# Eight-core two-layer hybrid trunk: loads, PSUM banks, weight slots, copies and down tiles at the stage seams reordered, and roots and evictions of the recurrence moved within a step

## Chip, cores and metric

The kernel runs on the 8 cores of one Trainium2 chip. Each core computes the same program on its own share of the batch (two context requests and one latent request) and reads its weights from HBM. The metric is the device time in microseconds (us) of the slowest core. A core has TensorE (PE, matmuls; PEld is its weight load), VectorE (DVE), ScalarE (ACT), GpSimd (POOL) and SyncE (SP), which run their own instruction streams and meet at semaphores; 16 DMA engines serve the queues of SP, ACT and POOL.

## What is computed

```python
def trunk_layer(x, cond, h0, p, grid_rows):          # two layers, context and latent tokens
    sh1, sc1, g1, sh2, sc2, g2 = split(silu(cond) @ w_mod + b_mod)
    h = rmsnorm(x, norm1_g) * (1 + sc1) + sh1
    zx, zg, zf, zc, zs, zgate = split(h @ w_in)
    xc = dwconv1d(zx, 4 taps)                         # A: RG-LRU in both directions
    h_f, h_b = rglru(xc, forward), rglru(xc, backward)   # a = exp(-8 r softplus(-lam)),
    y_a = (gelu(zg) * (h_f + h_b)) @ lru_out             # u = sqrt(1 - a*a) * i * xc, scan a*h + u
    y_b = real(fft2(zf)) @ fourier_out                # B
    za, zb = split(zc)                                # C
    y_c = silu(layernorm(dwconv1d(za * sigmoid(zb), 31 taps))) @ conf_out
    y_d = (bs * dwconv1d(cs * xs, 3 taps)) @ sc_out   # D
    x = x + g1 * (sum(sigmoid(zgate + b_gate) * [y_a, y_b, y_c, y_d]) @ w_o)
    uf = dwconv2d_3x3(h2 @ ffn_up)                    # h2: second rmsnorm, modulated
    ff_a, ff_v = split(uf)
    x = x + g2 * ((gelu(ff_a) * ff_v) @ ffn_down)
```

At the end y is the rmsnorm of x, and the context's last states of the recurrence are returned as well.

## The kernel before

A core holds 1536 tokens as three blocks of 512 (b = 0 is the context, 1 and 2 the latent request). Channels lie on the 128 partitions, so x (`XS`) is 8 tiles m of 128 x 1536 float32. A PE group is 128 x 512 in one of 8 PSUM banks. The five engine programs are written out by hand, in one fixed order each; counts of a first pass give the wait values. Weights come in 226 units of 128 x 2048 (float32 in HBM, bf16 in the 8 slots of `WS`), loaded by POOL's queue in the order of `UNITS`; `place_units` (L91) gives each unit the slot that comes free first, among those it may use, and `section` (L1286) issues a unit when PE has passed the slot's old user. A unit that must wait holds up all units behind it.

The stages of a layer:

- **Start** (first layer only, PE from L615, ACT from L875, SP L1403). Eight mod units (shift, scale and gate columns) are multiplied by silu(c); x comes from HBM by blocks on SP's queue (L1406 to L1410). For each block: `square` on ACT, `sums` on PE, `root` (Ln and Exp) on ACT, `scaled` on DVE, `affine` on ACT, which gives `hT`; then PE's zg tiles (L457 in `group`), evicted by ACT's gelu.
- **Recurrence**, steps c = 0 to 7 (a tile of 128 channels each). PE: zx of c+1, a fill, `conv` lru of c (banks 0 to 2), a fill, `recur` of direction 0, a fill, `recur` of direction 1, a fill; other groups take banks 3 to 7 in turn. The fills are listed in `FILL` (L230), four lists for each step: zg, zf, zb and za projections and Fourier steps f1 and f2. ACT: evictions of the fill, xb, `roots` (L823, the square roots of step c-1), the tanh and exp of both directions (`recur`, L828). POOL: `squares` (a*a) of both directions, `product` (L1318). DVE: `zx_evac`, `scan` (L1063: product u, then three scans) of c-1, fills, `total`, `gated` (which frees the lru banks).
- **G**: 32 gate steps (y, gate projection and merge), in the first layer with 40 more mod units.
- **wo**: 24 tiles, second norm. wo units 0 and 1 may use slots 6 and 7 only, 2 and 3 slots 0 to 5. At its start POOL clears `PD` (4 memsets, 2 diagonals), and DVE derives the modulation of later norms (`derive`).
- **ff**: up tiles for j = 0 and 1 (order `UPZ`), then for j = 0 to 21: up of j+2, the 3x3 convolution of j (L722, 56 matmuls). Evictions write `PD`, and 12 SP copies (L1455) for each j shift it into `RF` (in `XS`, and for one part in slots 6 and 7 of `WS`). SP first stores x to HBM (L1446) and waits for all of it.
- **dn** (down): 24 tiles of 22 matmuls (L739), x reloaded by SP, and the sums of the next norm. After the second layer: the final norm and the stores (L1469).

Of the kernel before, what the change touches and what calls it, by code (L numbers as in the profile page):

```python
# [33 lines left out]
def _units():  # L34

    seq = []
    for l in range(DEPTH):
        if l == 0:
            seq += [(0, "mod", u) for u in range(8)]
        seq += [(l, "zg", 0), (l, "zg", 1), (l, "zx", 0), (l, "zg", 2), (l, "zf", 0), (l, "bdx"), (l, "bda"), (l, "zx", 1),  # L40
                (l, "zf", 1), (l, "DC"), (l, "DP"), (l, "DS"), (l, "zx", 2), (l, "zg", 3), (l, "zb", 0), (l, "za", 0), (l, "zx", 3),
# [49 lines left out]
def place_units(tab):  # L91

    free = {s: (-1, None) for s in range(8)}
    for key in UNITS:
        l, kind = key[0], key[1]
        slots = range(8)
# [118 lines left out]
class Seen:  # L215
# [30 lines left out]
def build_program(tab):  # L246
# [18 lines left out]
    with ExitStack() as ctx:  # L265
# [75 lines left out]
        ff_in = [sem("ff_in0"), sem("ff_in1")]  # L341
        bias_in, cp_in, pt_in, par_in, cs_in, x_out, y_out = (sem("bias_in"), sem("cp_in"), sem("pt_in"), sem("par_in"), sem("cs_in"), sem("x_out"),
# [75 lines left out]

        def stores(which):

            return {("n2", 0): 48, ("n1", 1): 48 + 128, ("n2", 1): 96 + 128}[which]


        def pe_program(h):
# [59 lines left out]
            def sums(which, l, b, m, first, last):  # L484
# [3 lines left out]
                w.wait_ge(act_done, at(("sq", which, l, b, m)))  # L488
# [134 lines left out]
            for l in range(DEPTH):  # L623

                banks(0, 5)
                step("zg", l)
                for b in range(3):
# [4 lines left out]
                    if l == 0 and b < 2:  # L632
                        for m in range(8):
                            sums("n1", 0, b + 1, m, m == 0, m == 7)
# [21 lines left out]
                banks(0, 8)  # L656

# [38 lines left out]
                def up(j, b):  # L696
# [3 lines left out]
                    if b == 2:  # L700
                        through((l, "up", j))
                step("ff", l)
# [3 lines left out]
                for j in range(22):  # L706
                    step("up", l, j)
                    if j + 2 < 22:
                        for b in range(3):
                            up(j + 2, b)  # L710
                    w.wait_ge(pool_done, at(("dg", "ff", l, j)))
# [14 lines left out]

                banks(0, 5)
                nx = ("n1", 1) if l == 0 else ("nf", 1)
                for n, (p, m, b) in enumerate(DN):
                    if n % 6 == 0:  # L730
                        step("dn", l, p)
                    us = [weights((l, "dn", p, q)) for q in range(3)]
                    w.wait_ge(dve_done, at(("fact", l, 21, b)))
                    ps = bank(("dn", l, m, b))
                    for k in range(22):
                        if k == 11 and n:
                            sm, sb_ = DN[n - 1][1:]
                            sums(nx[0], nx[1], sb_, sm, sm == 0, sm == 7)
                        ins = h.matmul(ps[:, :], lhsT=us[k // 8][:, 256 * (k % 8) + 128 * (m % 2):256 * (k % 8) + 128 * (m % 2) + 128],  # L739
                                       rhs=ffact[:, k, BLK[b]], start=(k == 0), stop=(k == 21))  # L740
                    ins.then_inc(pe_done, tick("pe", ("dn", l, m, b)))
                    if n % 6 == 5:
                        for q in range(3):
                            through((l, "dn", p, q))
# [5 lines left out]
        def act_program(h):  # L750
# [124 lines left out]
            w.wait_ge(par_in, 48)  # L875
            w.wait_ge(dve_done, at(("lamabs",)))
            act(("lamexp",), small[:, 3, :], small[:, 1, :], AF.Exp)
            for ci in range(2):
                act(("scond",), scond[:, :, ci], pg[:, 8 + 8 * ci:16 + 8 * ci], AF.Silu)
            for m in range(8):  # L880
                square("n1", 0, 0, m)
            root("n1", 0, 0)
# [705 lines left out]
```

## Time and profile before

| | us |
|---|---|
| runs shown | 2783.72 (median), 2787.34, 2468.36 |
| profiled execution | 2473.54 |
| its span, slowest core (all: 2456.0 to 2472.0) | 2472.0 |
| PE, DVE, ACT, POOL busy | 2186.3, 971.3, 950.3, 419.5 |
| chain that ended last: PE, SP's queue, DMA, ACT, issue, DVE | 72%, 7%, 6%, 6%, 4%, 4% |

The page is one execution, taken on the slowest core. A row of the timeline is: start and duration in us, engine, line, operation, out<-in by the program's names, shape and count (xN: several instructions merged), and in brackets the idle time of the engine before it and what ended that. PE's granted clock has two levels, 1.2 and 2.4 GHz, and is shown as 0.5 and 1.0. The DMA share is the mean busy share of the 16 engines; it may pass 1 a little, as packets overlap.

### The profile page before, as it was taken

The page shows a single profiled execution, that of the slowest core. Times are in us where ns is not written, and L with a number is a line of the kernel's source. Part 1 is how long each engine was busy: PE and PEld are TensorE (multiplying, and loading weights), DVE is VectorE, ACT ScalarE, POOL GpSimd, SP SyncE. Part 2 cuts the span into 40 slices and gives each one's busy share as a digit, 9 for nine tenths or more (in the row PEclk, how much of TensorE's full clock was granted, in tenths as well). Part 3 has the DMA queues.
Part 4 walks back from the last instruction along what each step waited for, and adds up shares of the span by engine and source line. Part 5 has one row for each costly group of instructions (what it writes and reads, how often), then busy time and mean ns, then how long its engine had stood idle before and what let it go on. Part 6 is the DMA issues. An engine that isn't in the chain of part 4 may idle for free.

```text
span 2472.0 us, 36091 instructions; the slowest of 8 cores (2456.0 to 2472.0 us)
## 1 busy us (share of the span) xinstructions
PE 2186.3 (88%) x12944; PEld 963.2 (39%) x12944; DVE 971.3 (39%) x1341; ACT 950.3 (38%) x1360; POOL 419.5 (17%) x421
## 2 busy tenths in 40 slices
PE   2487978999998989997998788799999999999797
PEld 1133323444443434443443333244444444444343
DVE  1136574135445422322122656722644442322213
ACT  2556773254222522222145666523622252222211
POOL 1123334111112011110002323500000201111000
PEclk9698978999999999998998899799999999999898
DMA  9253444765876599999443434344352459999922
GB/s 189 65 108 78 75 97 71 157 114 117 193 133 123 146 231 236 228 221 256 127 109 84 86 82 89 74 95 90 76 153 35 120 136 232 228 228 225 259 46 103
DMA packets 117253, 340.61 MB, mean 138 GB/s; under 512 B 21076, under 2 KB 21332, under 8 KB 117080
## 3 DMA queue, kind: packets, MB, share of 16 engines
q1 hardware_dynamic: 84392, 220.78, 34.7%
q0 software_dynamic: 32688, 117.52, 27.7%
q8 instruction: 109, 1.79, 0.3%
q14 instruction: 64, 0.52, 0.1%
HBM read 267.47 MB, written 25.20 MB: 118 GB/s over the span
## 4 chain that ended last, share of the span: by engine, by line
PE 72%; SPq 7%; DMA 6%; ACT 6%; issue 4%; DVE 4%; POOL 0%; DVEq 0%; ACTq 0%; POOLq 0%
PE ps L457 53%; PE ps L739 9%; SPq L1455 6%; PE ps L722 5%; PE ps L506 2%; DMA XS<-PD 2%; DMA XS<-xin 2%; ACT XS L757 1%; DMA WS<-wpack 1%; DVE R L1074 1%; DVE R L981 1%; ACT R L757 1%; PE ps L489 1%; SPq L1416 1%; ACT L757 1%
## 5 line engine op out<-in xcount | busy, mean ns | idle before, releaser
L457 PE MATMUL ps<-hT,WS 128*128 128x512 bf16 x5568 | 1282.6, 386 | 56.8 <-ACT hT L757 30.6
L457 PEld LDWEIGHTS ps<-hT,WS 128*128 128x128 bf16 x5568 | 547.0, 99 | 751.2 <-issue 134.9
L1297 POOL DMA_DIRECT2D WS<-wpack x226 | 124.6, 559 | 1454.3 <-PE ps L457 412.0
L755 ACT ACTIVATE PD<-ps 128x512 bf16<-128x512 f32 x204 | 113.9, 599 | 479.1 <-DMA XS<-PD 194.5
L457 PE MATMUL ps<-R,WS 128*128 128x512 bf16 x1152 | 284.2, 384 | 12.5 <-DMA WS<-wpack 10.8
L995 DVE CAST PD<-ps 128x512 bf16<-128x512 f32 x180 | 117.9, 689 | 429.1 <-DMA XS<-PD 166.9
L757 ACT ACTIVATE TG<-ps,dpl 128x512 f32<-128x512 f32 x192 | 132.0, 687 | 375.9 <-PE ps L457 375.8
L739 PE MATMUL ps<-R,WS 128*128 128x512 bf16 x1056 | 237.5, 381 | 0.0
L722 PE MATMUL ps<-XS,DG 96*32 96x512 bf16 x2156 | 156.6, 408 | 44.3 <-DMA XS<-PD 31.0
L991 DVE SCALAR_TENSOR_TENSOR TG<-TG,ps 128x512 f32<-128x512 f32 x144 | 99.0, 687 | 236.9 <-ACT TG L757 207.5
L457 PEld LDWEIGHTS ps<-R,WS 128*128 128x128 bf16 x1152 | 111.7, 99 | 148.9 <-issue 22.3
L739 PEld LDWEIGHTS ps<-R,WS 128*128 128x128 bf16 x1056 | 103.6, 98 | 126.9 <-issue 3.8
L757 ACT ACTIVATE TG<-ps,ppt 128x512 f32<-128x512 f32 x156 | 105.8, 689 | 109.9 <-PE ps L722 94.2
L755 ACT ACTIVATE PD<-XS 128x512 bf16<-128x512 f32 x72 | 43.0, 625 | 240.4 <-DVE XS L991 193.2
L991 DVE SCALAR_TENSOR_TENSOR R<-ps,ppt,TG 128x512 bf16<-128x512 f32 x132 | 97.5, 750 | 87.5 <-ACT TG L757 53.4
L457 PE MATMUL ps<-PD,WS 128*128 128x512 bf16 x192 | 74.6, 472 | 60.0 <-ACT R L757 19.7
L981 DVE TENSOR_TENSOR R<-R,TG 128x512 bf16<-128x512 bf16 (+1 forms) x160 | 126.1, 791 | 0.0
L722 PEld LDWEIGHTS ps<-XS,DG 96*32 96x32 bf16 x2156 | 67.0, 101 | 129.9 <-issue 80.5
L991 DVE SCALAR_TENSOR_TENSOR XS<-ps,modT,XS 128x512 f32<-128x512 f32 x48 | 36.0, 751 | 186.5 <-PE ps L739 186.5
L1304 POOL TENSOR_TENSOR DG<-ident4t,PT 96x768 bf16<-96x768 bf16 (+3 forms) x76 | 91.8, 1211 | 99.1 <-PE ps L722 98.8
L1316 POOL TENSOR_TENSOR XS<-XS 128x1536 f32<-128x1536 f32 x16 | 53.4, 3336 | 300.6 <-ACT XS L757 300.6
L757 ACT ACTIVATE R<-ps,dpl 128x512 f32<-128x512 f32 x144 | 87.4, 692 | 14.7 <-PE ps L457 14.6
(114 smaller groups left out, 1696.6 us busy)
## 6 DMA issues: line engine op xcount, KB each, us to landing
WS<-wpack POOLq DMA_DIRECT2D x218, 512.0 KB, 9.6
XS<-PD SPq DMA_DIRECT2D x462, 212.8 KB, 8.1
XS<-PD SPq DMA_DIRECT2D x256, 96.4 KB, 2.2
XS<-xD SPq DMA_DIRECT2D x24, 768.0 KB, 9.8
WS<-PD SPq DMA_DIRECT2D x66, 212.8 KB, 8.7
xD<-XS SPq DMA_DIRECT2D x6, 2048.0 KB, 8.8
XS<-XS SPq DMA_DIRECT2D x96, 101.5 KB, 2.2
XS<-PD SPq DMA_DIRECT2D x96, 96.2 KB, 5.9
```

What stands on the lines that cost most here:

```text
L457: ins = h.matmul(out, lhsT=a, rhs=b, start=(i == 0), stop=(i == n - 1))
L722: ins = h.matmul(gview(ps[32 * g:32 * g + 32, :], b), lhsT=dg[0:96, o:o + 32], rhs=src, start=(kr == krs[0]), stop=(kr == krs[-1]))
L739: ins = h.matmul(ps[:, :], lhsT=us[k // 8][:, 256 * (k % 8) + 128 * (m % 2):256 * (k % 8) + 128 * (m % 2) + 128], rhs=ffact[:, k, BLK[b]], ...
L755: ins = h.activation(out=out, in_=in_, func=func, scale=scale)
L757: ins = h.activation(out=out, in_=in_, func=func, bias=bias, scale=scale)
L981: h.tensor_tensor(out=out, in0=in0, in1=in1, op=op).then_inc(dve_done, tick("dve", key, gives))
L991: h.scalar_tensor_tensor(out=out, in0=in0, scalar=scalar, in1=in1, op0=op0, op1=op1).then_inc(dve_done, tick("dve", key, gives))
L995: h.tensor_copy(out=out, in_=in_).then_inc(dve_done, tick("dve", key, gives))
L1297: h.dma_start(out=WS[:, slot, 0:n], in_=wpack[state["next"]][:, 0:n]).then_inc(ws_full[slot], 16)
L1304: h.tensor_tensor(out=dgr.of((name, l, i))[0:K, 0:32 * nq].rearrange("p (a b) -> p a b", b=32), in0=ident4[0:K, 1 if name == "conf" else 0 ...
L1316: h.tensor_tensor(out=sdir[d], in0=adir[d], in1=adir[d], op=ALU.mult).then_inc(pool_done, tick("pool", ("s2", l, c, d)))
L1455: h.dma_start(out=RF[j % 2][g][32 * s:32 * s + 32, :].rearrange("p (t n) -> p t n", t=2)[:, :, 0:1702], in_=PD[32 * g:32 * g + 32, 2 * (j ...
```

## The change

Weights: zg 3 moves ahead of the DFT units in `UNITS`; wo may use all slots. Start: x goes to POOL's queue, between the mod units; DVE squares four of a block's eight tiles; gelus of a block go behind the next block's affines; zg sums move into the middle of a block. Recurrence: `FILL` is dealt anew; roots go to the head of ACT's step; DVE's `scan` is split into `rooted` (u) and `scan` and goes ahead of the fills' evictions; POOL's state copies (`finals`) go ahead of its squares. Seams: after a recurrence the banks start at 3; zg of the second layer has seven banks, and its affines go between gelus; of the copies for j = 0 and 1 ACT issues half; block 2 of x is stored in two parts; at j = 20 and 21 PE begins down tiles 0 to 2; the last block's output is stored in four parts.

```diff
@@ UNITS, place_units, FILL
-(l, "zf", 1), (l, "DC"), (l, "DP"), (l, "DS"), (l, "zx", 2), (l, "zg", 3), (l, "zb", 0), ...
+(l, "zf", 1), (l, "zg", 3), (l, "DC"), (l, "DP"), (l, "DS"), (l, "zx", 2), (l, "zb", 0), ...
-        if kind == "wo" and key[2] < 2:
-            slots = (6, 7)
-        if kind == "up" or (kind == "wo" and key[2] >= 2):
-            slots = range(6)
+        slots = range(6) if kind == "up" else range(8)
-    ([], [("f1", 0), ("f1", 1)], [("f2", 0)], [("f2", 1)]),
-    ([("zg", 6)], [("f1", 2), ("f1", 3)], [("f2", 2)], [("f2", 3)]),
-    ([("zg", 7)], [("zb", 0)], [("zb", 1)], []),
-    ([("za", 0)], [("za", 1)], [], []),
-    ([("zb", 2)], [("zb", 3)], [], []),
-    ([("za", 2)], [("za", 3)], [], []),
+    ([("zg", 6), ("f1", 0)], [("f1", 1)], [("f2", 0)], [("f2", 1)]),
+    ([("zg", 7), ("f1", 2)], [("f1", 3)], [("f2", 2)], [("f2", 3)]),
+    ([("zb", 0)], [("za", 0)], [], []),
+    ([("zb", 1)], [("za", 1)], [], []),
+    ([("zb", 2)], [("za", 2)], [], []),
+    ([("zb", 3)], [("za", 3)], [], []),
@@ PE
-                banks(0, 5)
+                banks(0, 7 if l else 5)
                 step("zg", l)
...
                 banks(0, 8)
+                st["i"] = 3
                 for n, s in enumerate(GSEQ):
...
+                def down(n, k0, k1, bank_no=None):
+                    p, m, b = DN[n]
+                    if k0 == 0:
+                        bank(("dn", l, m, b), bank_no)
+                    for k in range(k0, k1):
+                        ws = weights((l, "dn", p, k // 8))
+                        w.wait_ge(dve_done, at(("fact", l, k, b)))
+                        ins = h.matmul(psr.of(("dn", l, m, b))[:, :], lhsT=ws[...],
+                                       rhs=ffact[:, k, BLK[b]], start=(k == 0), stop=(k == 21))
...
+                    elif j == 20:
+                        down(0, 0, 19, 0)
+                        down(1, 0, 19, 1)
+                        banks(3, 8)
+                        st["i"] = 2
+                    else:
+                        down(2, 0, 20, 2)
                     w.wait_ge(pool_done, at(("dg", "ff", l, j)))
...
+                down(3, 0, 21, 3)
+                down(0, 19, 22)
+                down(1, 19, 22)
+                down(2, 20, 22)
+                down(3, 21, 22)
@@ ACT
                 for c in range(8):
+                    if c:
+                        roots(l, c - 1)
                     fill(l, FILL[c][0])
...
-                    if c:
-                        roots(l, c - 1)
                     fill(l, FILL[c][1])
...
-                for j, b in UPZ:
+                for n, (j, b) in enumerate(UPZ):
                     pada(j, b)
+                    if b == 2:
+                        w.wait_ge(act_done, at(("pada", l, j, 2)))
+                        w.wait_ge(dve_done, at(("padv", l, j, 2)))
+                        w.wait_ge(x_out, stores(("n2", l)))
+                        if j == 1:
+                            w.wait_ge(x_late, 16 * (l + 1))
+                        grid_copies(h, j, (2, 3))
@@ DVE
                     if c < 7:
-                        zx_evac(l, c + 1)
+                        zx_evac(l, c + 1, (0, 1))
+                    if c:
+                        rooted(l, c - 1, 0)
+                    if c < 7:
+                        zx_evac(l, c + 1, (2,))
+                    if c:
+                        scan(l, c - 1, 0)
                     fill(l, FILL[c][0])
                     if c:
-                        scan(l, c - 1, 0)
+                        rooted(l, c - 1, 1)
+                        scan(l, c - 1, 1)
                     fill(l, FILL[c][1])
-                    if c:
-                        scan(l, c - 1, 1)
@@ POOL
+            section("start", upto=(0, "mod", 3))
+            x_load(0)
             section("start", upto=(0, "mod", 7))
             w.wait_ge(dve_done, at(("ident",)))
-            for u in range(8):
-                section("mod", u, upto=(0, "zg", 1))
+            section("mod", 1, upto=(0, "zg", 0))
+            x_load(1)
+            section("mod", 2, upto=(0, "zg", 1))
+            x_load(2)
...
+                    if c:
+                        finals(l, c - 1)
                     squares(l, c, 0)
                     if c:
                         product(l, c - 1)
@@ SP
-                for b in range(3):
+                for b in range(2):
                     w.wait_ge(dve_done, at(("x", "n2", l, b, 7)))
                     h.dma_start(out=xD[2 * l][:, :, BLK[b]], in_=XS[:, :, BLK[b]]).then_inc(x_out, 16)
+                w.wait_ge(dve_done, at(("x", "n2", l, 2, 4)))
+                h.dma_start(out=xD[2 * l][:, 0:5, BLK[2]], in_=XS[:, 0:5, BLK[2]]).then_inc(x_out, 16)
+                w.wait_ge(dve_done, at(("x", "n2", l, 2, 7)))
+                h.dma_start(out=xD[2 * l][:, 5:8, BLK[2]], in_=XS[:, 5:8, BLK[2]]).then_inc(x_late, 16)
...
+                    grid_copies(h, j, range(4) if j >= 2 else (0, 1))
```

## Rows read from the trace of the kernel before

**Rows 1.** The page's first part: busy us (share of the span) and instructions

```profile
PE 2186.3 (88%) x12944; PEld 963.2 (39%) x12944; DVE 971.3 (39%) x1341; ACT 950.3 (38%) x1360; POOL 419.5 (17%) x421
```

**Rows 2.** Windows by stage: us, busy (instructions) by engine, PEclk, DMA share, GB/s

```profile
0.00:110.00 110.00, 32.80 (x216) 13.76 (x216) 21.88 (x70) 47.77 (x72) 10.58 (x22) 0.85 0.69 140
110.00:382.00 272.00, 217.76 (x965) 87.81 (x966) 151.76 (x152) 174.86 (x223) 96.95 (x71) 0.86 0.41 84
...
877.00:1169.00 292.00, 276.95 (x2146) 122.02 (x2147) 87.28 (x126) 77.62 (x127) 39.22 (x38) 0.96 1.04 235
```

**Rows 3.** Timeline, start of the first layer, ACT and PE

```profile
72.83 4.27 ACT L755 ACTIVATE PD<-XS 128x512 bf16<-128x512 f32 x8 [19.02 <-DMA XS<-xin]
...
89.98 8.76 PE L457 MATMUL ps<-hT,WS 128*128 128x512 bf16 x32 [12.16 <-ACT hT L757]
...
110.05 29.69 PE L457 MATMUL ps<-hT,WS 128*128 128x512 bf16 x128 [9.58 <-ACT hT L757]
```

**Rows 4.** DMA queues in 0 to 100 us: packets, MB, share of 16 engines

```profile
q0 software_dynamic: 2448, 8.46, 50.2%
q1 hardware_dynamic: 3696, 6.91, 25.1%
```

**Rows 5.** Timeline, PE in the first recurrence, its larger waits

```profile
179.71 1.01 PE L457 MATMUL ps<-PD,WS 128*128 128x512 bf16 x2 [3.98 <-DVE R L981]
...
203.38 1.07 PE L528 MATMUL ps<-cs128t,R 128*128 128x256 bf16 x4 [4.55 <-ACT XS L755]
...
312.54 4.34 PE L457 MATMUL ps<-PD,WS 128*128 128x512 bf16 x9 [4.16 <-DVE XS L991]
...
381.75 23.46 PE L457 MATMUL ps<-hT,WS 128*128 128x512 bf16 x96 [8.25 <-DVE R L991]
```

**Rows 6.** Timeline, ACT in steps 5 to 7 of the first recurrence

```profile
303.39 1.28 ACT L757 ACT_TABLE_LOAD   x1
...
333.60 1.28 ACT L757 ACT_TABLE_LOAD   x1
334.89 1.57 ACT L757 ACTIVATE XS<-XS,consts 128x1536 f32<-128x1536 f32 x1
...
340.70 1.86 ACT L757 ACTIVATE R<-ps,dpl 128x512 f32<-128x512 f32 x3
...
349.61 1.67 ACT L757 ACTIVATE R<-R,dpl 128x1536 f32<-128x1536 f32 x1
...
358.14 1.28 ACT L757 ACT_TABLE_LOAD   x1
```

**Rows 7.** Timeline, DVE and POOL in step 6 of the first recurrence

```profile
336.64 1.76 DVE L981 TENSOR_TENSOR R<-R,XS 128x1536 f32<-128x1536 f32 x1 [7.99 <-ACT XS L757]
...
341.93 1.73 DVE L981 TENSOR_TENSOR R<-R,TG 128x1536 f32<-128x1536 f32 x1
...
352.09 3.12 POOL L1329 TENSOR_TENSOR R<-R 128x1536 bf16<-128x1536 bf16 x1 [2.01 <-DVE R L981]
```

**Rows 8.** Timeline, wo of the first layer, PE and DVE

```profile
785.89 8.96 PE L457 MATMUL ps<-R,WS 128*128 128x512 bf16 x32 [10.78 <-DMA WS<-wpack]
...
778.44 9.86 DVE L985 TENSOR_SCALAR der<-modT 128x8 f32<-128x8 f32 x1
```

**Rows 9.** Timeline, the start of ff in the first layer, DVE and PE

```profile
856.03 0.69 DVE L995 CAST PD<-ps 128x512 bf16<-128x512 f32 x1 [2.76 <-PE ps L457]
...
877.09 5.57 PE L722 MATMUL ps<-XS,DG 96*32 96x512 bf16 x56 [6.25 <-DMA XS<-PD]
```

**Rows 10.** Timeline, the end of ff in the first layer, PE

```profile
1150.38 5.46 PE L722 MATMUL ps<-XS,DG 96*32 96x512 bf16 x56 [7.80 <-DMA XS<-PD]
...
1162.41 0.61 PE L722 MATMUL ps<-XS,DG 96*32 96x512 bf16 x3 [6.56 <-DMA WS<-PD]
```

**Rows 11.** Timeline, zg of the second layer (PE) and the last stores (SP)

```profile
1308.04 31.46 PE L457 MATMUL ps<-hT,WS 128*128 128x512 bf16 x136 [5.99 <-ACT R L755]
...
2458.78 6.13 SPq L1469 DMA_DIRECT2D yS<-XS  x2
```

More of the change, by code:

```diff
@@ L631, in pe_program @@
                             sums("n1", 1, 2, 7, False, True)
-                    if l == 0 and b < 2:
-                        for m in range(8):
-                            sums("n1", 0, b + 1, m, m == 0, m == 7)
+                        if l == 0 and b < 2 and i == 1:
+                            for m in range(8):
+                                sums("n1", 0, b + 1, m, m == 0, m == 7)
                 through((l, "zg", 0))
@@ L725, in pe_program @@
                 through((l, "R1"))
+                nx = ("n1", 1) if l == 0 else ("nf", 1)
+                step("dn", l, 0)
+                down(3, 0, 21, 3)
[3 more added lines that the diff above has]
+                down(3, 21, 22)
                 banks(0, 5)
-                nx = ("n1", 1) if l == 0 else ("nf", 1)
-                for n, (p, m, b) in enumerate(DN):
+                st["i"] = 4
+                pending = [0, 1, 2, 3]
+                for n in range(4, len(DN)):
                     if n % 6 == 0:
[L731 to L741, printed above, removed]
+                        step("dn", l, n // 6)
+                    down(n, 0, 11)
+                    for i in range(min(2, len(pending))):
+                        sm, sb_ = DN[pending.pop(0)][1:]
+                        sums(nx[0], nx[1], sb_, sm, sm == 0, sm == 7)
+                    down(n, 11, 22)
+                    pending.append(n)
                     if n % 6 == 5:
                         for q in range(3):
-                            through((l, "dn", p, q))
+                            through((l, "dn", n // 6, q))
                 if l:
@@ L875, in act_program @@
             w.wait_ge(par_in, 48)
+            for ci in range(2):
+                act(("scond",), scond[:, :, ci], pg[:, 8 + 8 * ci:16 + 8 * ci], AF.Silu)
             w.wait_ge(dve_done, at(("lamabs",)))
             act(("lamexp",), small[:, 3, :], small[:, 1, :], AF.Exp)
[L878 to L882, printed above, removed]
-            for b in range(3):
+            for b in range(3):
+                for m in range(4):
+                    square("n1", 0, b, m)
+                for m in range(4, 8):
+                    sqr["n1"].take(("n1", 0, b, m))
+                root("n1", 0, b)
                 for m in range(8):
                     affine("n1", 0, b, m)
-                if b < 2:
-                    for m in range(8):
-                        square("n1", 0, b + 1, m)
+                if b:
                     for i in range(4):
-                        evac(("gelu", 0, i, b), ("zg", 0, i, b), act1[:, i, BLK[b]], same, AF.Gelu)
-                    root("n1", 0, b + 1)
+                        evac(("gelu", 0, i, b - 1), ("zg", 0, i, b - 1), act1[:, i, BLK[b - 1]], same, AF.Gelu)
             for l in range(DEPTH):
@@ L897, in act_program @@
                             root("n1", 1, 2)
-                            for m in range(8):
-                                affine("n1", 1, 2, m)
+                        if l and (b, i) in ((0, 2), (0, 3), (1, 0), (1, 1)):
+                            k = 4 * b + i - 2
+                            affine("n1", 1, 2, 2 * k)
+                            affine("n1", 1, 2, 2 * k + 1)
                 if l:
@@ L1068, in scan @@
                 tt(("u", l, c, d), i_, i_, sdir[d], ALU.mult)
-                own()
+            def scan(l, c, d):
+                i_, a_ = ih[(2 * c + d) % 4], adir[d]
+                own(("u", l, c, d))
                 for lo, hi, init in ((0, 256, 0.0), (256, 512, 0.0), (512, 1536, pg[:, 24 + (l * 2 + d) * 8 + c:25 + (l * 2 + d) * 8 + c])):
@@ L1198, in dve_program @@
                     fill(l, FILL[c][3])
-                scan(l, 7, 0)
-                scan(l, 7, 1)
+                for d in range(2):
+                    rooted(l, 7, d)
+                    scan(l, 7, d)
                 total(l, 7)
@@ L1316, in squares, with finals @@
                 h.tensor_tensor(out=sdir[d], in0=adir[d], in1=adir[d], op=ALU.mult).then_inc(pool_done, tick("pool", ("s2", l, c, d)))
-            def product(l, c):
+            def finals(l, c):
                 for d in range(2):
@@ L1325, in product @@
                         pool_done, tick("pool", ("st", l, c)))
+            def product(l, c):
                 w.wait_ge(dve_done, at(("sum", l, c)))
@@ L1373, in pool_program @@
                             zero(("scz", l, i), PD[:, i, :])
+                        finals(l, 7)
                         product(l, 7)
```

72 lines of the change are left out of this document (49 added, 23 removed).

## The prediction, made before the changed kernel ran

> **What bounds the kernel now.** The page's busy line comes first: TensorE (PE) works 2186.3 us of a span of 2472.0, VectorE (DVE) and ScalarE (ACT) 39% each [rows 1]. So at most some 286 us of PE idle can be won, and besides that what PE loses at the lower of its two clocks. Where they lie is read from the windows by stage [rows 2]: of the first 110 us PE is busy 32.8; in a recurrence 217.8 of 272, at a mean granted clock of 0.86; in the gated ConvFFN ("ff") 277 of 292, with the 16 DMA engines at a share of 1.04. The second layer repeats the last two to within 2 us. The projections between them have hardly a gap. Then each gap is opened in the timeline, to see what ended it. The profiled execution took 2473.54 us, 1.5 more than its span; the sum is made against that. The runs shown are 2783.72 (the median), 2787.34 and 2468.36: the profile stands beside the lowest, 310 us under the median, and the forecast is for an execution like it.
>
> **Start.** Block 1 of x lands at 72.8, ACT squares it, and PE begins that block's zg tiles at 90.0, those of block 2 at 110.05 [rows 3]: a block costs 20.1 us of squares, sums, root, affines and gelus that follow one another. Before that the kernel waits for loads: x on SP's queue shares the DMA engines with the weight units on POOL's. In the first 100 us the two queues hold the engines 50.2 and 25.1 us for 8.46 and 6.91 MB [rows 4]. That is 50.2/16 = 3.1 us for one of 16 units and 25.1 x 2.1/6.91 = 7.6 us for one 2.1 MB block of x. The change puts x on POOL's queue in a fixed order: four mod units, x0, four mod units, zg0, x1, zg1, x2. With about 5.5 us until data flows and for the small loads (an estimate), x0 lands at 5.5 + 4 x 3.1 + 7.6 = 25.5, the sixth mod unit, behind which PE's sums stand, at 31.7, x1 at 25.5 + 5 x 3.1 + 7.6 = 48.6, x2 at 59.3. A block's chain from its landing to its tiles was 90.0 - 72.8 = 17.2 us; four of the eight squares (a row of eight took 4.27) go to DVE: 2.1 less, 15.1. Block 0's tiles start at 31.7 + 15.1 = 47. The next ones follow at 20.1 - 2.1 and about 1 less because gelus go behind the affines: 17 each, 64 and 81; x1 and x2 are there in time. 81 instead of 110.05: **-29**. The bounds: nothing later in the chain, -32; and if block 2 can't land before all loads of the stage are through (5.5 + 75.3 = 80.8 us, then 12 us of sums, root and affines), 93: -17. I take -29, as the order of the queue is written in the program.
>
> **Recurrences** (eight steps c in each layer). PE's larger waits [rows 5] are of three kinds. At 179.7 a bank waits for a DVE eviction behind a scan (3.98). At 203.4 a bank waits for ACT, which has two square roots ahead of the evictions (4.55, and a DVE cast right after; both again in c = 3). At 312.5 a convolution-branch eviction stands behind a scan (4.16; again in c = 7). At 381.75 the first xs tile waits for a bank that `gated` of the last step holds (8.25). The second layer has the same ones within 1 us. New order: ACT takes the roots at the head of the step, DVE scans before the evictions of `FILL`, and the fills are dealt so that each step has one ahead of the convolution and one behind it.
>
> What a new step costs is the longest ring through the engines. ACT after the last exp: table load 1.28 and root 1.57 [rows 6]; DVE: product u and three scans, 341.93 - 336.64 = 5.29 for a direction [rows 7], twice, with one zx eviction between (0.7) and one za eviction behind (0.7); PE 0.4; ACT: tanh and exp of both directions, from 340.70 to 351.28 = 10.6 [rows 6], of which 1.2 run before the last bank comes free. 1.28 + 1.57 + 10.58 + 1.4 + 0.4 + 9.4 = 24.6, and with some 0.15 us at each of seven changes of engine 25.6. Before, from table load to table load, 333.60 - 303.39 = 30.2. Steps c = 4 and 5 thus win about 5 each, c = 6 and 7, which were already short (358.14 - 333.60 = 24.5 [rows 6]), lose 1 each: -8, but the unit za 0, now used in step 4, is only issued when POOL has done the squares of step 3: +2. Steps 2 and 3: the 24 zg matmuls that go from c = 4 to earlier fills cover 24 x 0.22 = 5.3 us of waits (136 matmuls take 31.46 us in rows 11), and one `fourier1` less follows another: -7. Step 1: no wait at 179.7, and part of the low clock behind it: -5. The end: the first xs tile takes bank 3, not 0, -8.25, with about 1 for other banks: -7. Together -25 in a layer, **-50**. POOL's `finals` ahead of its squares only let `total` start sooner; that lies off this ring. The bounds: only the end's wait goes, -14; PE waits for nothing but the ring and the clock is full, -72.
>
> **wo in the first layer.** PE waits 10.78 us for the unit wo 0 [rows 8], because it may only use slots 6 and 7. Free slots are found some four units earlier: the load is issued about 25 us before. What is late next: three small DVE operations on `der` that stood 9.86 us, until POOL's memsets and diagonals were through at 788.3 [rows 8]. PE has banks for four tiles (some 7 us) until the first sums need DVE: the first wait moves to about 785 to 788 instead of the end of the first 32 matmuls, 785.9 + 9.0 = 794.9: 7 to 10. **-7.** By this row DVE stands for the whole of POOL's series. The Trainium skill (SBUF — State Buffer, section Who interferes with whom) has it that the one that comes second waits for the other's instruction, not for a series. By that rule the seam would win 10, and the sum would be 3 us lower; the row decides here.
>
> **up and ff.** Half of the copies of j = 0 and 1 go to ACT's queue, and the store of block 2 is split. Before, PE waits 6.25 us for j = 0 [rows 9]. But the copies were released by the DVE eviction that ends at 856.7 [rows 9], not by the store, and that isn't moved. From there the DMA engines are full (share 1.04 in the stage [rows 2]), so the copies land when their bytes and those of the up units are through, whichever queue issues them; only the first issues gain about 1 us. ACT's six issues also delay its own next eviction by some 4 us, which PE's wait hides. **-1** in each layer, **-2**; -8 each if issue was all that held the copies, +3 if ACT's delay isn't hidden.
>
> **Down tiles at the end of ff.** PE waits 7.80 us for the copies of j = 20 and 6.56 for those of j = 21, and then runs 56 matmuls in 5.46 us at the lower clock [rows 10]; in the second layer the same within 1 us. Into the first gap go 38 matmuls (38 x 0.22 = 8.4), into the second 20 (4.4): all 58 vanish from the later stage, 12.8 us. The copies set when these gaps end and don't move. Their inputs are the `fact` of j up to 18 and 19, banks 0 to 2 are free, the units of dn 0 are issued as `up` 16 to 18 free their slots, three turns of j or more ahead. A remaining gap of 2 us costs less clock: 0.2. -13 a layer, **-26**. If a gap that is filled only partly keeps the clock low: -10 each; if the clock stays up: -16.
>
> **Others.** zg of the second layer: PE waits 5.99 us for gelus behind root and affines [rows 11]. With two more banks PE gets to block 2 itself, and there waits for the affines, which now share ACT with gelus: -1.5. The end: two stores of 2 MB, issued 5.5 us apart [rows 11], are bound by the bytes; pairs of rows start earlier, the last waits behind the first: -1.5. The earlier scond and the sums inside block 0's tiles weigh nothing: the start's waits for loads hide them.
>
> **Sum.** 29 + 50 + 7 + 2 + 26 + 1.5 + 1.5 = 117; 2473.5 - 117 = **2356.5**, in its own range 2335 to 2380.
>
> **Rivals.**
> *The steps keep their length:* a step is a ring already, and the roots ahead of the evictions only turn it. For it: DVE and ACT are busy 56% and 64% of a recurrence [rows 2], neither is full, and PE's waits are short. Against it: waits at 179.7 and 203.4 are caused by order. Then only the end's 7 remains: 117 - 36 = 81, 2392.5. Chance 0.18.
> *x comes late on POOL's queue:* -17 instead of -29, 2368.5. For it: all 15 MB now pass one queue; against it: nothing in the order. A rule of the Trainium skill goes the same way (SBUF — State Buffer, section SBUF: two separate sides): descriptors of such loads are written by GpSimd and stop while certain DVE operations run. In the start DVE's operations are short. Chance 0.08.
> *More comes back:* the ring gives 36 a layer and the ff start 7: 117 + 22 + 12 = 151, 2322.5. Chance 0.12.
> *Slower:* in the recurrence ACT waits at the head of a step for the square of direction 1, which stands behind POOL's product (3.12 us, from 352.09 [rows 7]). From the exp's end at 351.28 to the roots' end that is some 11 us. PE covers it with five banks, 8.6 us of tiles. If nothing covers it (banks still held from the step before), 14 steps lose 11 each, 154; without the recurrences' 50 the rest wins 67: 2473.5 - 67 + 154 = 2560. It decides from 67/14 = 4.8 us a step. Against it: the roots were already late in the old order, and evictions behind them now wait less. Chance 0.03.
> *Little change:* steps unchanged, x late, and the down tiles give nothing: 2392.5 + 12 + 26 = 2430.5. Chance 0.04.
>
> **How the numbers follow.** The forecast has 0.55. About 2% (49 us) is what a measurement of this kernel can tell from no change: under 2424 is faster, 0.93; 0.04 within; 0.03 slower. The range reaches from the richer case (2318) past the one with unchanged steps (2400).
>
> **What would show it.** Right: PE's zg of block 2 near 81; no wait of 8 us before xs; sqrt table loads 25 to 26 us apart in steps 4 to 6; no 10.78 before wo; still a DMA wait of about 5 before j = 0, and small ones at j = 20 and 21. Wrong: block 2 later than 93, steps of 30 us, a wait on ACT at the step's head, new waits on weight units in step 4.

## The result and the profile after

The changed kernel took 2359.8 us (median of four runs, 2357.9 to 2366.7); the ratio to the kernel before is 0.9557, 95% interval 0.9545 to 0.957. Two of the three runs shown before (2783.72 and 2787.34) were disturbed and are left out, so the comparison is with some 2470 us, beside which the forecast was made. The profiled execution took 2358.64 us, the forecast was 2356.5, in its range of 2318 to 2400: a gain of 114.9 us from 2473.54 where 117 was worked out. How the gain is made up is another matter, as the stages show.

The page's first part, which answers to [rows 1]: PE is busy for 92% of a span of 2357.1 us. It lost 20 us of busy time, so some 95 of the 115 us were idle time.

```profile
PE 2166.1 (92%) x12944; PEld 960.5 (41%) x12944; DVE 981.4 (42%) x1353; ACT 940.2 (40%) x1345; POOL 434.6 (18%) x424
```

Windows by stage of the changed kernel, slowest core (core 5), as in [rows 2]: the start is 29 us shorter, the first recurrence 245 us instead of 272 at a clock of 0.90 instead of 0.86, ff is as long as it was.

```profile
0.00:81.00 81.00, 29.32 (x217) 13.83 (x218) 29.40 (x82) 35.63 (x54) 13.43 (x25) 0.88 0.92 190
81.00:326.00 245.00, 212.85 (x965) 87.70 (x964) 154.74 (x150) 170.84 (x222) 97.93 (x68) 0.90 0.44 91
...
818.00:1110.00 292.00, 285.20 (x2202) 126.36 (x2202) 86.73 (x125) 77.06 (x127) 39.17 (x38) 0.99 1.04 232
```

Between the starts of the same matmuls in both traces (a step's first convolution matmul, the first conformer convolution, the first and last sum of wo, the first and last ff convolution, the last sum of down) each core's stages can be compared. The medians over the eight cores, after minus before, in us, the range over the cores in brackets:

| stage | first layer | second layer | forecast, each |
|---|---|---|---|
| start, to step 0 | -28.3 [-30.5, -26.9] | | -29 |
| recurrence, steps 0 to 3 | -9.8 | -11.5 | -12 |
| steps 4 to 6 | -10.0 | -8.0 | -7 |
| step 7 and on to the conformer | -7.1 | -6.9 | -6 |
| from there to the first sum of wo | -6.6 [-10.9, -0.2] | 0.0 | -7, 0 |
| wo | +2.6 [1.3, 2.9] | 0.0 | 0 |
| up, to the first ff convolution | +0.7 [-1.2, 2.7] | +0.4 [-0.5, 3.2] | -1 |
| ff | +1.0 [-3.1, 3.6] | -3.3 [-7.8, 3.4] | 0 |
| down | -12.5 | -12.5 | -13 |
| zg of the second layer / the end | -1.7 | +0.9 [-1.6, 4.6] | -1.5 / -1.5 |

They add up to -112.6; the median span fell from 2464.4 to 2351.5. The new `FILL` also moves one projection tile of 24 matmuls, some 5.2 us of PE, out of steps 4 to 6 into steps 0 to 3, so these two rows can't be held against the forecast one by one; their sum can.

Start, timeline of ACT and PE (in [rows 3] block 1 landed at 72.83 and block 2's tiles began at 110.05). Blocks 0 and 1 land at 27.9 and 49.4, the tiles begin at 48.2, 63.5 and 80.9; the forecast had 25.5 and 48.6, and 47, 64 and 81.

```profile
27.89 2.19 ACT L787 ACTIVATE PD<-XS 128x512 bf16<-128x512 f32 x4 [17.62 <-DMA XS<-xin]
...
48.24 5.21 PE L461 MATMUL ps<-hT,WS 128*128 128x512 bf16 x16 [7.17 <-ACT hT L789]
...
49.39 2.19 ACT L787 ACTIVATE PD<-XS 128x512 bf16<-128x512 f32 x4 [1.40 <-DMA XS<-xin]
...
63.47 6.12 PE L461 MATMUL ps<-hT,WS 128*128 128x512 bf16 x16 [4.84 <-ACT hT L789]
...
80.89 9.40 PE L461 MATMUL ps<-hT,WS 128*128 128x512 bf16 x32 [6.12 <-ACT hT L789]
```

First recurrence, PE's larger waits and ACT in steps 4 to 7 (answering to [rows 5] and [rows 6]). The 8.25 us of wait before xs are 0.57, but three waits for evictions that stand behind a scan remain, the first two in steps 2 and 3 (DVE's casts of `fourier1`), the third in step 7 (`za` 3). On ACT the sqrt table is loaded the moment the last exp ends (274.22 + 1.67 = 275.89); before, it came 6.9 us later (349.61 + 1.67 = 351.28, then 358.14). The steps are 27.1 and 26.3 us.

```profile
176.34 2.04 PE L461 MATMUL ps<-PD,WS 128*128 128x512 bf16 x4 [3.88 <-DVE XS L1035]
...
208.54 2.04 PE L461 MATMUL ps<-PD,WS 128*128 128x512 bf16 x4 [2.98 <-DVE XS L1035]
...
274.22 1.67 ACT L789 ACTIVATE R<-R,dpl 128x1536 f32<-128x1536 f32 x1
275.90 1.28 ACT L789 ACT_TABLE_LOAD   x1
...
302.97 1.28 ACT L789 ACT_TABLE_LOAD   x1
...
319.15 4.34 PE L461 MATMUL ps<-PD,WS 128*128 128x512 bf16 x9 [4.64 <-DVE XS L1031]
...
325.93 4.43 PE L461 MATMUL ps<-hT,WS 128*128 128x512 bf16 x10 [0.57 <-ACT R L789]
...
329.30 1.28 ACT L789 ACT_TABLE_LOAD   x1
```

wo of the first layer, POOL, DVE and PE (answering to [rows 8]), and the window behind PE's wait. DVE's `der` operations stand until POOL's series of memsets and diagonals is through (727.17 + 2.92 = 730.1); PE's wait is now 5.07 us, and behind it PE runs for 6 us at a mean clock of 0.53, nearly all of it at the lower level of 1.2 GHz: 3.62 us for eight matmuls.

```profile
721.30 5.92 POOL L1378 MEMSET PD<- 128x1706 bf16 x4
...
722.58 7.54 DVE L1025 TENSOR_SCALAR der<-modT 128x8 f32<-128x8 f32 x1
...
727.17 2.92 POOL L1372 TENSOR_TENSOR DG<-ident4t,PT 96x768 bf16<-96x768 bf16 x2
...
732.54 0.58 PE L496 MATMUL ps<-R,onesb 128*128 128x512 bf16 x1 [5.07 <-ACT R L787]
732.92 3.62 PE L461 MATMUL ps<-R,WS 128*128 128x512 bf16 x8
```

```profile
732.00:738.00 6.00, 5.46 (x14) 2.02 (x15) 2.40 (x4) 2.79 (x5) 0.00 (x0) 0.53 0.01 3
```

Start and end of ff in the first layer, PE (answering to [rows 9] and [rows 10]). The wait for j = 0 is still there, 7.07. Of those for j = 20 and 21 (7.80 and 6.56) 0.26 and 4.37 are left around the 38 and 20 down matmuls, and j = 20's 56 matmuls take 3.21 us, no longer 5.46.

```profile
818.29 5.47 PE L750 MATMUL ps<-XS,DG 96*32 96x512 bf16 x56 [7.07 <-DMA XS<-PD]
...
1084.65 8.38 PE L719 MATMUL ps<-R,WS 128*128 128x512 bf16 x38
1093.28 3.21 PE L750 MATMUL ps<-XS,DG 96*32 96x512 bf16 x56 [0.26 <-DMA XS<-PD]
1096.42 4.49 PE L719 MATMUL ps<-R,WS 128*128 128x512 bf16 x20
1105.28 0.40 PE L750 MATMUL ps<-XS,DG 96*32 96x512 bf16 x3 [4.37 <-DMA WS<-PD]
```

### The profile page after: what moved, and what is told of

It is laid out like the page before. It is cut to its first block, busy times and chain, and to the rows that moved or that the text cites. A ratio compares the mean times of both kernels' runs of the same rounds, so it can differ in the third digit from the quotient of the medians.

```text
span 2357.1 us, 36104 instructions; the slowest of 8 cores (2347.1 to 2357.1 us)
## 1 busy us (share of the span) xinstructions
PE 2166.1 (92%) x12944; PEld 960.5 (41%) x12944; DVE 981.4 (42%) x1353; ACT 940.2 (40%) x1345; POOL 434.6 (18%) x424
## 4 chain that ended last, share of the span: by engine, by line
PE 76%; SPq 5%; ACT 5%; DMA 4%; DVE 4%; issue 4%; ACTq 0%; POOL 0%; DVEq 0%; POOLq 0%
PE ps L461 57%; PE ps L719 8%; PE ps L750 5%; SPq L420 4%; PE ps L513 3%; DMA XS<-PD 2%; DMA WS<-wpack 1%; ACT R L789 1%; PE ps L496 1%; DMA WS<-PD 1%; DVE R L1118 1%; ACT XS L789 1%; ACT hT L789 1%; DVE R L1021 1%; SPq L1493 1%
## 5 line engine op out<-in xcount | busy, mean ns | idle before, releaser
L461 PE MATMUL ps<-hT,WS 128*128 128x512 bf16 x5568 | 1281.5, 386 | 27.1 <-ACT hT L789 22.8
L750 PE MATMUL ps<-XS,DG 96*32 96x512 bf16 x2156 | 150.7, 396 | 25.1 <-DMA XS<-PD 17.8
L461 PE MATMUL ps<-PD,WS 128*128 128x512 bf16 x192 | 67.8, 428 | 61.3 <-ACT R L789 23.5
L1372 POOL TENSOR_TENSOR DG<-ident4t,PT 96x768 bf16<-96x768 bf16 (+3 forms) x76 | 98.5, 1297 | 103.2 <-PE ps L750 102.8
L787 ACT ACTIVATE PD<-XS 128x512 bf16<-128x512 f32 x60 | 36.8, 629 | 184.4 <-DVE XS L1031 165.2
L1031 DVE SCALAR_TENSOR_TENSOR R<-TG,ps 128x512 bf16<-128x512 f32 x48 | 33.0, 687 | 145.1 <-PE ps L461 94.3
```

Source lines behind the costliest of these rows:

```text
L461: ins = h.matmul(out, lhsT=a, rhs=b, start=(i == 0), stop=(i == n - 1))
L750: ins = h.matmul(gview(ps[32 * g:32 * g + 32, :], b), lhsT=dg[0:96, o:o + 32], rhs=src, start=(kr == krs[0]), stop=(kr == krs[-1]))
L787: ins = h.activation(out=out, in_=in_, func=func, scale=scale)
L1031: h.scalar_tensor_tensor(out=out, in0=in0, scalar=scalar, in1=in1, op0=op0, op1=op1).then_inc(dve_done, tick("dve", key, gives))
L1372: h.tensor_tensor(out=dgr.of((name, l, i))[0:K, 0:32 * nq].rearrange("p (a b) -> p a b", b=32), in0=ident4[0:K, 1 if name == "conf" else 0 ...
```

## The experiments

Each starts from the changed kernel, but for `e11_roots_alone`. The stages are compared as in the table, medians over the eight cores; rows are of the slowest core.

**The start: the queue or the chain?** `e1_x_on_sp` gives the loads of x back to SP's queue.

```diff
-            x_load(0) ... x_load(1) ... x_load(2)      # POOL, among the units
+            h.dma_start(out=XS[:, :, BLK[0]], ...)     # SP
+            for b in (1, 2):
+                w.wait_ge(pe_done, at(("mod", 0, 2 * b + 2)))
+                h.dma_start(out=XS[:, :, BLK[b]], ...)
```

> The changed kernel, with the three loads of x back on SP's queue and their old waits (blocks 1 and 2 behind the sums of mod 4 and mod 6); squares on DVE, gelus behind the affines and everything else stay as changed. Theory (the place of x in POOL's queue brings the start's 29 us): PE's zg of block 2 begins at 100 to 107 instead of 80.9, and the run is 19 to 26 us longer than the changed kernel's 2358.6, some 2381. Rival (the shorter chain of squares and gelus brings them): zg of block 2 by 90, the run at most 9 us longer.

Measured: 2382.3 us, ratio 0.9639 (0.962 to 0.9657), as the theory had it; the start is 20.8 us longer on the median core, all else within what cores differ by. Timeline, ACT and PE: blocks 0 and 1 land 11 and 22 us later than in the changed kernel.

```profile
38.77 2.19 ACT L787 ACTIVATE PD<-XS 128x512 bf16<-128x512 f32 x4 [29.18 <-DMA XS<-xin]
...
71.14 2.19 ACT L787 ACTIVATE PD<-XS 128x512 bf16<-128x512 f32 x4 [17.98 <-DMA XS<-xin]
...
100.66 14.69 PE L461 MATMUL ps<-hT,WS 128*128 128x512 bf16 x57 [6.12 <-ACT hT L789]
```

`e10_chain_old` keeps x in POOL's queue and takes the chain back: eight squares on ACT, gelus ahead of the root.

```diff
-                for m in range(4):
+                for m in range(8):
                     square("n1", 0, b, m)
...                                                  # in short; DVE's squares go, too
-                root("n1", 0, b); affines; gelus of b - 1
+                gelus of b - 1; root("n1", 0, b); affines
```

> The changed kernel with the start's chain as before: all eight squares of a block on ACT, gelus ahead of the root; x stays in POOL's queue. Theory (the start won 28.3 us, of which x on POOL's queue is 20.8, so the shorter chain is the other 7.5): PE's zg of block 2 begins at 86 to 90 instead of 80.9, 5 to 9 us lost. Rival (with x early the chain hides behind PE's work): at most 2 us lost.

Measured: profiled execution 2373.97 us; the start is 9.0 us longer [7.9, 11.0], the top of the theory's range, and far from the rival's 2. PE, block 2's tiles:

```profile
90.90 24.30 PE L461 MATMUL ps<-hT,WS 128*128 128x512 bf16 x102 [10.20 <-ACT hT L786]
```

The two parts, 20.8 and 9.0, make up the 28.3 with little overlap; the queue is the larger.

**The recurrences: which of the orders?** `e2_both_orders_old` takes back ACT's and DVE's order, `e3_evict_first` DVE's alone, `e4_old_fill` the table `FILL` with unit zg 3, `e9_bank0` the first bank of xs; `e11_roots_alone` is the kernel before with nothing but ACT's roots moved.

```diff
# e2, ACT (e11 is the reverse, in the kernel before)
-                    if c:
-                        roots(l, c - 1)
                     fill(l, FILL[c][0])
                     ... xb evictions ...
+                    if c:
+                        roots(l, c - 1)
# e2 and e3, DVE, in short
-  zx (0, 1); rooted 0; zx (2,); scan 0; fill 0; rooted 1; scan 1; fill 1; fill 2
+  zx (0, 1, 2); fill 0; rooted 0; scan 0; fill 1; rooted 1; scan 1; fill 2
# e9, PE
-                st["i"] = 3
```

> The changed kernel with both engines' old order in a recurrence: ACT's roots behind the xb evictions, DVE's evictions of FILL ahead of the scans (zx evictions all ahead too). FILL itself, units and banks stay as changed. Theory (the order shortens the ring): steps 4 to 6 are 28 to 30 us again instead of 26 to 27, 10 to 20 us lost in each layer, run near 2390. Rival (FILL, dealt one fill ahead and one behind each convolution, does it): steps 4 to 6 stay at 26 to 27, at most 4 us lost in a layer.

> The changed kernel with DVE's old order alone: evictions of FILL ahead of the scans (u stays apart from its scans), ACT's roots stay at the head of the step. Theory (scans ahead of evictions are part of the gain): 3 to 8 us lost in each layer, run near 2370. Rival (what is won comes from ACT's roots; PE's remaining waits of 3.9, 3.0 and 4.6 us at 176.3, 208.5 and 319.2 stand behind a scan of direction 1): those three waits shrink below 1.5 us and 4 to 9 us are won in each layer, run near 2346.

> The changed kernel with FILL and the place of unit zg 3 as before; the engines' orders stay as changed. Theory (terms of the forecast: 24 zg matmuls as cover and fourier1 dealt apart are worth 7 us in steps 2 and 3, one fill on each side of the convolution most of the rest): 7 to 14 us lost in each layer, run near 2380. Rival (with the engines' new order the place of the fills no longer matters): within 3 us in each layer.

> The changed kernel with the first xs tile behind the recurrence on bank 0 again, instead of bank 3. Theory (banks 0 to 2 are held by the last step's product of the gate, which waits for the scans): PE waits some 8 us ahead of xs and each layer loses 6 to 7 us; run near 2372. Rival (the shorter ring frees banks 0 to 2 in time): at most 2 us lost in a layer.

> The kernel before, with one part of the change alone: ACT's square roots at the head of a step, ahead of the evictions. Theory (the place of the roots is the larger part of what the recurrences win, with any FILL): 8 to 18 us won in each layer in steps 1 to 6, the wait of 8.25 ahead of xs stays; run near 2445 beside 2470 before. Rival (roots and FILL only win together): less than 5 us in each layer.

Measured, in the recurrence of each layer (steps 0 to 3, 4 to 6, 7 and on):

| kernel | first layer | second layer | time, us |
|---|---|---|---|
| both orders old | +9.5 +10.2 +3.3 = +23.0 | +14.9 +10.0 +1.4 = +26.3 | 2410.0, profiled |
| DVE's order old | -0.3 +0.6 -0.7 = -0.5 | -0.8 +0.8 -1.1 = -1.1 | 2357.4, ratio 0.9533 (0.9513 to 0.9553) |
| FILL old | +0.6 +0.6 +2.6 = +3.8 | +1.6 +1.6 +1.0 = +4.2 | 2366.0, ratio 0.9566 (0.9551 to 0.9582) |
| xs on bank 0 | 0 +0.1 +1.1 = +1.2 | +0.1 0 +0.9 = +1.0 | 2365.6 (two runs) |
| roots alone, against the kernel before | -16.1 -7.3 -3.0 = -26.4 | -16.1 -4.7 -2.8 = -23.6 | 2423.1, ratio 0.9814 (0.9771 to 0.9856) |

The roots alone win 50.0 us in the kernel before, more than their theory's 8 to 18 a layer, and about what the whole change wins in the recurrences (26.9 and 26.4). The interval of the ratio reaches over 0.98, so the whole run alone would leave the gain short of a clear 2%; the recurrence is shorter on each of the eight cores, by 23.2 to 27.0 us in the first layer and 20.5 to 26.6 in the second. DVE's scans ahead of its evictions win nothing, against both the theory and the rival of `e3_evict_first`. Both orders together cost 23.0 and 26.3 when taken back, more than that theory's 10 to 20, so in the changed kernel, too, ACT's roots carry nearly all of it (by difference: they were not taken back alone there). The old `FILL` costs 3.8 and 4.2, between its theory's 7 to 14 and its rival's 3; the old bank 1.2 and 1.0, as its rival had it. Timeline of `e11_roots_alone`, ACT and PE: the sqrt load follows the exp at once (303.93 + 1.67 = 305.60), the step is 27.6 us, the bank that waited 3.98 us for an eviction behind a scan [rows 5] waits 1.14, and the 8.63 us ahead of xs are still there.

```profile
185.68 0.59 PE L457 MATMUL ps<-PD,WS 128*128 128x512 bf16 x2 [1.14 <-DVE R L981]
...
303.93 1.67 ACT L757 ACTIVATE R<-R,dpl 128x1536 f32<-128x1536 f32 x1
305.62 1.28 ACT L757 ACT_TABLE_LOAD   x1
...
333.19 1.28 ACT L757 ACT_TABLE_LOAD   x1
...
360.94 19.42 PE L457 MATMUL ps<-hT,WS 128*128 128x512 bf16 x78 [8.63 <-DVE R L991]
```

In `e2_both_orders_old` the waits of the kernel before return beside the new FILL (PE):

```profile
149.05 1.01 PE L461 MATMUL ps<-PD,WS 128*128 128x512 bf16 x2 [3.98 <-DVE R L1021]
...
178.98 1.07 PE L461 MATMUL ps<-PD,WS 128*128 128x512 bf16 x2 [4.55 <-ACT XS L787]
183.17 2.04 PE L461 MATMUL ps<-PD,WS 128*128 128x512 bf16 x4 [3.12 <-DVE XS L1035]
```

In `e9_bank0` PE waits 2.79 us ahead of xs, not 8: with the other parts in place the last product is nearly done when PE comes.

```profile
328.75 11.51 PE L461 MATMUL ps<-hT,WS 128*128 128x512 bf16 x44 [2.79 <-DVE R L1030]
```

**Do the three waits that remain count?** `e8_casts_between` puts the evictions of three steps between u and its scans.

```diff
                     if c:
                         rooted(l, c - 1, 1)
+                    if c in (2, 3, 7):
+                        fill(l, FILL[c][1])
+                    if c:
                         scan(l, c - 1, 1)
-                    fill(l, FILL[c][1])
+                    if c not in (2, 3, 7):
+                        fill(l, FILL[c][1])
```

> A step beyond the changed kernel: in steps 2, 3 and 7 DVE's evictions of the fill behind the convolution (fourier1's casts, za 3) go between u and the scans of direction 1, instead of behind the scans. Theory (PE's waits of 3.9, 3.0 and 4.6 us there stand on the step's path): these waits fall below 1 us and each layer wins 5 to 9 us, run near 2345. Rival (they are slack of a ring that the roots and scans set, as the old DVE order, which also shrank two of them, won next to nothing): less than 2 us in each layer.

Measured: 2345.0 us, ratio 0.9489 (0.9468 to 0.951), the fastest of all kernels here. The recurrences are 7.2 and 7.6 us shorter (-3.1 -0.6 -3.5, -3.5 -0.7 -3.5). PE's waits at the same places fall to 1.47, 2.15 (both now for an eviction by ACT) and 1.11:

```profile
179.91 0.71 PE L461 MATMUL ps<-PD,WS 128*128 128x512 bf16 x2 [1.47 <-ACT XS L787]
...
211.41 0.71 PE L461 MATMUL ps<-PD,WS 128*128 128x512 bf16 x2 [2.15 <-ACT XS L787]
...
312.97 0.38 PE L461 MATMUL ps<-PD,WS 128*128 128x512 bf16 x1 [1.11 <-DVE XS L1031]
```

The waits did not fall below 1 us, but the gain is the theory's 5 to 9: they were on the path. In `e3_evict_first` two of them were shorter too (2.56 and 1.43), but there the first `fourier1`'s casts stood ahead of u and the scan of direction 0: u began at 170.4 instead of 162.1. That may be what took the gain back; it was not tried by itself.

**The down tiles.** `e5_no_early_down` runs the 58 matmuls behind ff.

```diff
                     elif j == 20:
-                        down(0, 0, 19, 0)
-                        down(1, 0, 19, 1)
                         banks(3, 8)
                         st["i"] = 2
-                    else:
-                        down(2, 0, 20, 2)
...
-                down(3, 0, 21, 3)                        # and the four remainders
+                for n in range(4):
+                    down(n, 0, 22, n)
```

> The changed kernel without the 58 matmuls of the down stage ahead of j = 20 and 21 in ff; they run after ff instead, everything else as changed. Theory (the copies alone set the end of ff, and the 58 matmuls stand in PE's waits for them): waits of 6 to 9 us each come back ahead of j = 20 and 21, ff ends at the same time, and each layer loses 12 to 14 us; run near 2385. Rival (in the changed kernel PE, not the copies, sets the end of ff): ff ends earlier without them and each layer loses 6 us or less.

Measured: ratio 0.9644 (0.9609 to 0.9678), profiled execution 2383.44 us. Down is 12.5 and 12.6 us longer, as the theory had it, and ff as long as with them (-1.0 and +2.0, the cores between -3.7 and +7.3). The waits are back:

```profile
1089.48 5.51 PE L746 MATMUL ps<-XS,DG 96*32 96x512 bf16 x56 [8.46 <-DMA XS<-PD]
...
1100.89 0.61 PE L746 MATMUL ps<-XS,DG 96*32 96x512 bf16 x3 [5.90 <-DMA WS<-PD]
```

**The copies' queue and wo's slots.**

```diff
# e6_one_queue, in short
-                        grid_copies(h, j, (2, 3))                                # ACT
-                    grid_copies(h, j, range(4) if j >= 2 else (0, 1))            # SP
+                    grid_copies(h, j, range(4))
# e7_wo_two_slots, in short
-        slots = range(6) if kind == "up" else range(8)
+        slots = range(8)
+        if kind == "wo" and key[2] < 2: slots = (6, 7)
+        if kind == "up" or (kind == "wo" and key[2] >= 2): slots = range(6)
```

> The changed kernel with all 24 copies of j = 0 and 1 on SP's queue again (none issued by ACT; the store of block 2 stays split). Theory (the DMA engines are full from the copies' release, and two queues let the copies of j = 1 share them with those of j = 0, so that j = 0 lands later): PE's first ff matmul comes 1 to 2 us earlier against the last wo sum in each layer. Rival (the second queue does bring the copies earlier, and the 1.2 and 1.5 us lost there come from the up units): it comes 2 to 6 us later.

> The changed kernel with the old rule for slots (wo 0 and 1 only in slots 6 and 7, wo 2 and 3 only in 0 to 5). Theory (the wait for unit wo 0 is what PE lost, and about 2.6 us of that come back as a low clock behind the next wait): a wait of 9 to 12 us for wo 0 in the first layer, the last wo sum 3 to 5 us later there, nothing in the second layer. Rival (the full 7 of the forecast belong to the slots): 6 to 8 us later.

`e6_one_queue` took 2358.9 us, ratio 0.9546 (0.9525 to 0.9567): the same as the changed kernel. Up to the first ff convolution it is 0.6 and 0.2 us shorter on the median core, -2.7 to +0.1 over the cores of both layers. That is less than the theory's 1 to 2 and contrary to the rival: the second queue brings nothing. (The rival's 1.2 and 1.5 us lost are +0.7 and +0.4 on the median core, as in the table.)

`e7_wo_two_slots` took 2369.0 us, ratio 0.9587 (0.9552 to 0.9621). In the first layer the first sum of wo comes 5.7 us later and 2.6 of them come back by the last sum: the theory's 3 to 5 on the median core, with the cores from -2.6 to +7.7. But in the second layer 5.8 are lost as well, 2.1 to 7.9 over the cores, which neither expected: there wo 1 is now waited for, where the kernel before had no such wait. Why was not traced. PE, both layers:

```profile
731.94 8.72 PE L465 MATMUL ps<-R,WS 128*128 128x512 bf16 x31 [11.88 <-DMA WS<-wpack]
...
1868.90 5.30 PE L465 MATMUL ps<-R,WS 128*128 128x512 bf16 x16 [6.04 <-DMA WS<-wpack]
```

## Why the prediction held in sum, and which of its steps failed

**Start (29; 28.3 measured): right, with two small errors that cancel.** The order of the queue put the landings of blocks 0 and 1 within 2.4 us of the forecast. PE's first sums began at 34.88, not 31.7; the forecast had added to that the chain from a landing, squares included, though these run before the sums: the 13.4 us from there to block 0's tiles are less than its 15.1. The rival "x late on POOL's queue" fell. The Trainium skill (SBUF — State Buffer, section SBUF: two separate sides) would have such loads held up by certain DVE work; here POOL issued the last load of x at 17.50, before DVE's first square at 27.90, and until then no DVE operation took more than 0.35 us, so this start does not put the rule to the test.

**Recurrences (50; 53.3): the size right, its make-up wrong.** This is the step that failed. The forecast split 25 a layer into 6 net for the ring of steps 4 to 7, 7 for the fills of steps 2 and 3, 5 for DVE's scans ahead of evictions in step 1, and 7 for the bank of xs. Undone one at a time, the fills are worth 3.8 and 4.2, DVE's order -0.5 and -1.1, the bank 1.2 and 1.0; the roots, alone and in the old kernel, 26.4 and 23.6. That the sum came out near 50 is luck as far as this split goes. The chain of waits had been read only one link back. The bank at 179.7 waited for an eviction behind a scan, so the forecast put the loss down to the order of scan and eviction. But one link further back DVE itself had waited 10.09 us for ACT's root, and ACT loaded the sqrt table for it only at 169.90, although the exp that feeds it had ended at 159.13 and POOL's squares at 162.01. In between ACT idled 4.74 us, waiting for PE, and did evictions. The kernel before, ACT, POOL and DVE ahead of the wait at 179.7:

```profile
157.46 1.67 ACT L757 ACTIVATE R<-R,dpl 128x1536 f32<-128x1536 f32 x1
163.86 1.28 ACT L755 ACT_TABLE_LOAD   x1 [4.74 <-PE ps L457]
...
169.90 1.28 ACT L757 ACT_TABLE_LOAD   x1
...
159.26 2.75 POOL L1316 TENSOR_TENSOR TG<-R 128x1536 f32<-128x1536 f32 x1 [2.48 <-ACT R L757]
...
172.94 1.76 DVE L981 TENSOR_TENSOR R<-R,XS 128x1536 f32<-128x1536 f32 x1 [10.09 <-ACT XS L757]
```

When the root comes at once, the bank's wait falls from 3.98 to 1.14 with DVE's order untouched. The parts overlap, so their single prices don't add up to the whole. What the bank would be worth in the old kernel, where the 8.63 remains, was not tried, and POOL's `finals` were not undone alone.

**Waits that DVE's new order was to remove.** The kind of wait named for 179.7 still stands in steps 2, 3 and 7 of the changed kernel, and moving three evictions ahead of their scans wins 7.2 and 7.6 us a layer (`e8_casts_between`).

**Steps of 25.6 us:** 27.1 and 26.3 were measured, and the path is another one. The forecast's ring gave PE 0.4 us and went through DVE's scans. In the changed kernel PE closes it: after its last wait for a tanh at 271.37 it works without a pause until the next tanh can start at 292.39, and 48 of its matmuls take 12.89 us, at a granted clock of 0.59 from 271.4 to 278.0, where 48 take 10.52 at the full clock (at 189.76). The second root's 0.65 us of wait for POOL's square is not on this path: DVE takes it up only at 284.89, behind its scans. PE, changed kernel:

```profile
271.37 0.58 PE L461 MATMUL ps<-PD,WS 128*128 128x512 bf16 x1 [1.96 <-ACT R L789]
271.95 12.89 PE L461 MATMUL ps<-hT,WS 128*128 128x512 bf16 x48
...
286.72 5.35 PE L461 MATMUL ps<-hT,WS 128*128 128x512 bf16 x24
```

From load to load, the steps of 30.7, 30.2 and 24.5 us (272.68 to 358.14 in the trace before) are now 26.4, 27.1 and 26.3: 4.3 and 3.1 won where 5 each were given, 1.8 lost where 1 was.

**wo (7; 3.9 in the first layer, the cores from -8.1 to +2.7): the place right, the size off.** PE's wait moved to where POOL's series ends, as forecast: 732.5, which is 54.9 us ahead of 787.4 on the old clock of this stage (the last matmuls ahead of wo lead by 54.9), between 785 and 788. What was not counted is that the new wait leaves PE at the lower clock behind it, 2.6 us; and the old wait of 10.78 was one core's, it is 6.7 to 11.7 us over the eight. By the rule of the Trainium skill (SBUF — State Buffer, section Who interferes with whom) that the one that comes second waits for the other's instruction, the seam would win 10. Here DVE again stood 7.54 us, until POOL's whole series was through, so the row decides as it did before.

**up and ff (1 a layer; +0.7 and +0.4 lost): nothing gained.** `e6_one_queue` shows that the queue does not matter, and from 800 to 818.3 us, when PE's wait for the copies ends, the DMA share is 1.02 to 1.06: the engines are full, as the forecast had it. Where the half microsecond goes stays open; it is less than cores differ by.

**Down tiles (13 a layer; 12.5): right.** `e5_no_early_down` gives back just that, with ff's end unmoved: the copies set it. The gap that remains ahead of j = 21 was put at 2 us; it is 4.37 and 2.27, as j = 20's matmuls ahead of it are faster.

**zg and the end (1.5 each):** 1.7 measured for zg; the end's 1.5 can't be seen among the cores' -1.6 to +4.6. Neither was undone alone.

Of the other rivals, "the steps keep their length" fell (30.7 and 30.2 us became 26.4 and 27.1), and with it "little change"; "more comes back" fell, as the recurrences won some 27 a layer, not 36, and the start of ff nothing. "Slower" fell: ACT's wait at the head for POOL's square is 0.65 us in steps 4 and 5, far from the 4.8 at which it would decide.

## What to carry to other kernels

When a wait ends with an instruction that stood in a queue, ask what that one had waited for, and go on until an engine did something else while its input was ready; the price belongs there, not to the last link. On an engine that serves a loop-carried ring (work of one step that the next one needs) and evictions, it paid here to put the ring's operation first, and evictions that free a bank into the places where the ring does not need the engine. Undo parts one at a time and also do them alone: their prices overlap, and a sum can come out right for wrong reasons.

## What the runs showed that was not expected

One move of two ScalarE instructions per step was worth 50 us of 2470, with the other parts of the same stages adding some 3 us on top of it. A wait of PE costs again after its end: behind 5.07 us of idling eight matmuls took 3.62 us at a clock of 0.53 and the next eight 2.30, where eight take 1.89 at the full one. And the old rule for wo's slots, harmless in the second layer of the kernel before, cost 5.8 us there once the other parts were changed.
